# Two-layer conditioned decoder on eight cores: VectorE's gating product, GpSimd's norm work and the first chunks' gates in another order

### What is the reference?

```python
for l in range(2):
    mod = silu(c) @ ada_w[l] + ada_b[l]            # shift1, scale1, gate1, shift2, scale2, gate2
    h = rms_norm(x, norm1_g) * (1 + scale1) + shift1
    u_pool, r_q, r_k, r_v, r_g, g_q, g_k, g_v, g_a, g_g = split(h @ w_in)
    y_pool = causal_multiscale_pool(u_pool, pool_w, pool_scale)
    y_ret = silu(r_g) * head_rms(chunkwise_retention(rotary(r_q), rotary(r_k), r_v))
    la = log_sigmoid(g_a @ gla_wa2 + gla_ba) / 16  # the decay ("gates") of the gated attention
    # b = cumsum(la) in each chunk; queries times exp(b), keys times exp(-b), state times exp(b_last)
    y_gla = silu(g_g) * head_rms(chunked_gla(g_q, g_k, g_v, la)) * gla_norm_g
    x = x + gate1 * (concat(y_pool, y_ret, y_gla) @ w_out)
    h = rms_norm(x, norm2_g) * (1 + scale2) + shift2
    u = causal_depthwise_conv(h @ w_up, conv_w, conv_b)   # width 3, 2 x 2816 channels
    x = x + gate2 * ((silu(g) * a) @ w_down)              # a, g = split(u)
out = rms_norm(x, final_g)
```

### What does the change do?

Five things change.
1. VectorE's gating product (`v_qkg`) stands ahead of the output's multiplication (`v_y1`) in each iteration.
2. GpSimd waits for y (`v_y`) after the padded keys and before its norm work, in every iteration with a chunk to finish.
3. Chunk 1's gates move from iteration 0 into the prologue on TensorE, ScalarE and GpSimd: the logits go to bank 7 behind chunk 0's, chunk 0's cumulative sums go to bank 6, chunk 1's follow ahead of iteration 0.
4. VectorE's norm for the second block of each layer moves from iteration 0 to the end of iteration -1.
5. In layer 0's feed-forward part 22 of 24 rows of ada_t are done in the up loop and not 19. The other two stand at m = 5 in the first half, as before; in the second half they stand at m = 1, behind the w_down transfer for tile 4 and the next row of w_in, and not at m = 0. No line that issues a w_down transfer is itself changed.

```diff
+    def pool_gate(e, n):
+        e.wait_ge(a_sph.sem, n + 1); e.wait_ge(a_spb.sem, n + 1)
+        g_sp.up(e.tensor_tensor(spb, spb, sp3[:, 0, :, 0:48], ALU.subtract))
...
     def pool_iter(e, l, t):
-        if in_c(t):
-            e.wait_ge(a_sph.sem, n + 1); e.wait_ge(a_spb.sem, n + 1)
...
+        if in_c(t) and n != 1:
+            pool_gate(e, n)
...
             g_kp.up(ins)
+            if n == 0:
+                pool_gate(e, 1)
+        if in_t(t):
+            e.wait_ge(v_y.sem, g + 1)
...
     def pool_ffn(e, l):
-                if l == 0 and j < 19:
+                if l == 0:
                     pool_am(e, 24 * hf + j)
...
                     e.wait_ge(v_n2.sem, 6)
-                    for i in range(19, 24):
+                    for i in range(22, 24):
                         pool_am(e, i)
...
-                if r == 1 and m == 0:
-                    for i in range(43, 48):
+                if r == 1 and m == 1:
+                    for i in range(46, 48):
                         pool_am(e, i)
...
     def pe_begin(e):
         p_gl.up(e.matmul(ps[6][:, 256:448], gaT[:, 0:128], wa2b, start=True, stop=True))
+        p_gl.up(e.matmul(ps[7][:, 0:192], gaT[:, 128:256], wa2b, start=True, stop=True))
...
-        pe_cs(e, 0, ps[7], 0)
+        pe_cs(e, 0, ps[6], 256)
         pe_tr(e, 0)
...
         pe_proj(e, 1, 1792, 2176, 3, p_v)
+        e.wait_ge(v_tr.sem, 1)
+        pe_cs(e, 1, ps[6], 192)
...
     def pe_iter(e, l, t):
         if len(mods(l, t)):
-            e.wait_ge(v_mod.sem, 2)
+            e.wait_ge(v_mod.sem, 2); e.wait_ge(a_e1.sem, 2)
...
-            pe_cs(e, n, ps[6], 192)
+            if n != 1:
+                pe_cs(e, n, ps[6], 192)
...
+    def act_gate(e, n, gl):
+        e.wait_ge(p_gl.sem, n + 1); e.wait_ge(v_zero.sem, 1); e.wait_ge(g_sp.sem, 3 * n)
+        a_e1.up(e.activation(spb, gl.rearrange("p (h d) -> p h d", h=4), AF.Exp, scale=-1.0))
+        e.wait_ge(a_e1.sem, n + 1); e.wait_ge(p_cs.sem, n)
+        a_sph.up(e.activation(sp3[:, 0, :, 0:48], spb, AF.Ln, bias=onec, scale=1.0))
+        a_spb.up(e.activation(spb, spb, AF.Ln, bias=onec, scale=1.0))
...
     def act_iter(e, l, t):
                           ps[6][:, 0:256].rearrange("p (a x i) -> p a x i", a=2, x=2)))
+        if n == 0:
+            act_gate(e, 1, ps[7][:, 0:192])
...
     def act_ffn(e, l):
-                if l == 0 and 1 < j < 21:
+                if l == 0 and j > 1:
                     act_am(e, 24 * hf + j - 2)
...
     def dve_iter(e, l, t):
-        if t == -3 or (t >= 0 and ga_duo(t) is not None):
...
+        if t == -3 or (t > 0 and ga_duo(t) is not None):
+            dve_h(e, l, 0 if t == -3 else ga_duo(t))
...
             v_ss.up(e.tensor_reduce(ss, sqO.rearrange("p (h v) -> p h v", h=8), AX.X, ALU.add))
+        if in_c(t):
+            e.wait_ge(p_qkg.sem, n + 1); e.wait_ge(a_eb.sem, n + 1)
+            v_qkg.up(e.tensor_tensor(qkt[:, 8:16, 0:48], ps[4][:, 0:384] ...
         if in_t(t):
             e.wait_ge(a_rs.sem, g + 1)
             v_y1.up(...
-        if in_c(t):
-            e.wait_ge(p_qkg.sem, n + 1); e.wait_ge(a_eb.sem, n + 1)
-            v_qkg.up(...
...
             v_tr.up(ins)
+        if t == -1:
+            dve_h(e, l, 1)
```

More of the change, by code:

```diff
@@ L536, in pool_h2 @@
         g_h2.up(ins)
+    def pool_gate(e, n):
+        e.wait_ge(a_sph.sem, n + 1); e.wait_ge(a_spb.sem, n + 1)
+        g_sp.up(e.tensor_tensor(spb, spb, sp3[:, 0, :, 0:48], ALU.subtract))
+        e.wait_ge(g_sp.sem, 3 * n + 1)
+        g_sp.up(e.tensor_copy(sp3[:, 1, :, 0:48], spb))
+        e.wait_ge(g_sp.sem, 3 * n + 2)
+        g_sp.up(e.tensor_tensor(sp3[:, 2, :, 0:48], spb, sp3[:, 1, :, 0:48], ALU.subtract))
     def pool_iter(e, l, t):
@@ L777, in pe_iter @@
             e.wait_ge(v_tr.sem, nn(n))
-            p_gl.up(e.matmul(ps[6][:, 0:192], gaT[:, 128 * (c % 2):128 * (c % 2) + 128], wa2b, start=True, stop=True))
+            if n != 1:
+                p_gl.up(e.matmul(ps[6][:, 0:192], gaT[:, 128 * (c % 2):128 * (c % 2) + 128], wa2b, start=True, stop=True))
         if 13 <= t < 16:
@@ L1103, in act_iter @@
         n = 16 * l + c
-        if in_c(t):
[L1106 to L1113, removed]
+        if in_c(t) and n != 1:
+            act_gate(e, n, ps[6][:, 256:448] if n == 0 else ps[6][:, 0:192])
         if 13 <= t < 16:
@@ L1121, in act_iter @@
             e.wait_ge(p_cs.sem, n + 1); e.wait_ge(v_qkg.sem, n); e.wait_ge(g_R.sem, nn(n - 1))
-            cs = ps[7][:, 0:194] if n == 0 else ps[6][:, 192:386]
+            cs = ps[6][:, 256:450] if n == 0 else ps[6][:, 192:386]
             e.activation(ebn[:, 0:192], cs[:, 0:192], AF.Exp, bias=lnscc, scale=-1.0 / 16.0)
@@ L1216, in act_ffn @@
                 if l == 0:
-                    for i in range(19, 24):
+                    for i in range(20, 24):
                         act_am(e, i)
             elif l == 0:
-                for i in range(43, 48):
+                for i in range(44, 48):
                     act_am(e, i)
@@ L1390, in dve_wo, with dve_h @@
             v_x.up(e.scalar_tensor_tensor(xs, ps[4 + b][:, 256 * i:256 * i + 256], modT[:, l, 16 + m0 + i:17 + m0 + i], xs, ALU.mult, ALU.add))
+    def dve_h(e, l, du):
+        e.wait_ge(g_n1.sem, 8 * l + du + 1); e.wait_ge(p_gg.sem, nn(16 * l + 2 * du - 2)); e.wait_ge(p_ga.sem, nn(8 * l + du - 1))
+        for k in range(KC):
+            ins = e.tensor_scalar(hT[:, du % 2, k, :], xn[:, k, :], a12[:, l, 0, k:k + 1], modT[:, l, k:k + 1], ALU.mult, ALU.add)
+        v_h.up(ins)
     def dve_iter(e, l, t):
@@ L1428, in dve_iter @@
             v_ss.up(e.tensor_reduce(ss, sqO.rearrange("p (h v) -> p h v", h=8), AX.X, ALU.add))
+        if in_c(t):
+            e.wait_ge(p_qkg.sem, n + 1); e.wait_ge(a_eb.sem, n + 1)
+            v_qkg.up(e.tensor_tensor(qkt[:, 8:16, 0:48], ps[4][:, 0:384].rearrange("p (c d) -> p c d", c=8), ebn.rearrange("p (c d) -> p c d", c=8), ALU.mult))
         if in_t(t):
@@ L1432, in dve_iter @@
                                     rs8.rearrange("p (b h) -> p b h", b=2).unsqueeze(3).broadcast_to([128, 2, 4, 96]), ALU.mult))
-        if in_c(t):
-            e.wait_ge(p_qkg.sem, n + 1); e.wait_ge(a_eb.sem, n + 1)
-            v_qkg.up(e.tensor_tensor(qkt[:, 8:16, 0:48], ps[4][:, 0:384].rearrange("p (c d) -> p c d", c=8), ebn.rearrange("p (c d) -> p c d", c=8), ALU.mult))
         if in_t(t):
```

### Where does the old version spend its time?

The page is one execution under the profiler, slowest core; times in us unless marked ns, Lnnn a source line. Parts: engine busy times, 40 slices in busy tenths (PEclk is TensorE's granted clock), DMA queues, the critical chain, the costliest instruction groups (busy, mean ns, idle before and its releaser), DMA issues.

```text
span 1597.0 us, 29592 instructions; the slowest of 8 cores (1583.8 to 1597.0 us)
## 1 busy us (share of the span) xinstructions
PE 1470.5 (92%) x10154; PEld 849.7 (53%) x10239; DVE 991.5 (62%) x1368; ACT 822.8 (52%) x1419; POOL 811.7 (51%) x714
## 2 busy tenths in 40 slices
PE   0479999989999999999897999998999999999998
PEld 0357777764444444444345677776444444444457
DVE  6556776777777327776125677677777632777545
ACT  3365566655666317776116566664554420666432
POOL 3456665565776446776544555556334450334301
PEclk9989999999999999999999999999999999999999
DMA  9973441028767448774781000002644542644362
GB/s 278 187 177 68 77 78 15 2 45 166 155 150 153 81 107 151 150 154 94 134 159 44 2 2 1 2 2 41 103 76 73 79 88 44 109 76 74 48 170 107
DMA packets 40273, 148.60 MB, mean 93 GB/s; under 512 B 5568, under 2 KB 5824, under 8 KB 38208
## 3 DMA queue, kind: packets, MB, share of 16 engines
q0 software_dynamic: 26304, 90.31, 35.2%
q1 hardware_dynamic: 13392, 54.03, 10.5%
q10 hardware_dynamic: 432, 2.36, 0.4%
HBM read 228.58 MB, written 8.39 MB: 148 GB/s over the span
## 4 chain that ended last, share of the span: by engine, by line
PE 73%; DMA 8%; DVE 8%; issue 4%; ACT 4%; POOL 2%; DVEq 0%; ACTq 0%; SPq 0%; POOLq 0%
PE ps L945 35%; PE ps L735 12%; PE ps L965 11%; PE ps L744 5%; PE ps L1024 3%; DMA arena<-w_up 2%; DMA arena<-w_in 2%; DMA arena<-ada_w 2%; DVE arena L1406 1%; PE ps L722 1%; DMA arena<-w_down 1%; DVE arena L1428 1%; PE ps L730 1%; DVE arena L1424 1%; DMA arena<-ada_t 1%
## 5 line engine op out<-in xcount | busy, mean ns | idle before, releaser
L945 PE MATMUL ps<-arena 128*128 128x512 bf16 x2728 | 598.8, 380 | 7.0 <-DMA arena<-w_up 2.7
L945 PEld LDWEIGHTS ps<-arena 128*128 128x128 bf16 x2784 | 272.0, 98 | 333.0 <-issue 5.4
L614 POOL TENSOR_TENSOR arena<-arena 128x1024 bf16<-128x1024 f32 x88 | 207.2, 2354 | 275.2 <-ACT arena L1249 275.2
L1490 DVE SCALAR_TENSOR_TENSOR arena<-ps,arena 128x1023 f32<-128x1023 f32 x176 | 225.7, 1283 | 149.7 <-ACT arena L1241 149.6
L735 PE MATMUL ps<-arena 128*128 128x384 bf16 (+1 forms) x1736 | 297.6, 325 | 1.4 <-ACT arena L1125 1.1
L1491 DVE SCALAR_TENSOR_TENSOR arena<-ps,arena 128x1022 f32<-128x1022 f32 x176 | 225.5, 1281 | 18.4
L735 PEld LDWEIGHTS ps<-arena 128*128 128x128 bf16 x1736 | 166.2, 99 | 89.8 <-issue 8.0
L1241 ACT ACTIVATE arena<-ps,arena 128x1022 f32<-128x1022 f32 (+1 forms) x176 | 212.1, 1205 | 0.2 <-issue 0.2
L965 PE MATMUL ps<-arena 128*128 128x512 bf16 x904 | 201.6, 381 | 6.5 <-DMA arena<-w_down 4.9
L1510 DVE SCALAR_TENSOR_TENSOR arena<-ps,arena 128x512 f32<-128x512 f32 (+2 forms) x80 | 50.7, 642 | 219.2 <-PE ps L965 157.0
L965 PEld LDWEIGHTS ps<-arena 128*128 128x128 bf16 x924 | 90.5, 98 | 114.2 <-issue 8.3
(11 more groups left out here) (189 smaller groups left out, 1895.7 us busy)
## 6 DMA issues: line engine op xcount, KB each, us to landing
arena<-w_up POOLq DMA_DIRECT2D x88, 512.0 KB, 6.5
arena<-ada_t SPq DMA_DIRECT2D x48, 512.0 KB, 4.1
arena<-w_down POOLq DMA_DIRECT2D x32, 704.0 KB, 9.4
arena<-w_in POOLq DMA_DIRECT2D x16, 644.0 KB, 19.2
arena<-ada_w SPq DMA_DIRECT2D x16, 512.0 KB, 15.6
arena<-ada_w POOLq DMA_DIRECT2D x32, 256.0 KB, 6.7
outT<-arena SPq DMA_DIRECT2D x7, 1024.0 KB, 3.9
arena<-xT SPq DMA_DIRECT2D x6, 1024.0 KB, 7.1
```

The source lines that it names most:

```text
L614: g_act.up(e.tensor_tensor(actb[:, j, :], Y[:, j % 2, 0, :], Y[:, j % 2, 1, :], ALU.mult))
L945: ins = e.matmul(pair(u)[:, 512 * tb:512 * tb + 512], wu[:, J % 3, k, 128 * q:128 * q + 128], src[:, k, :], start=(k == 0), stop=(k == KC ...
L1490: chain(e, e.scalar_tensor_tensor(Yb[:, 1:1024], P[:, 0:1023], col(("cw", l), 44 + ch, 1), Yb[:, 1:1024], ALU.mult, ALU.add))
```

### What were the times without the change?

| | |
|---|---|
| Runs | 1595.59, 1596.03, 1849.3 us; median 1596.03 |
| Profiled execution | 1598.23 us; span of its slowest core, core 4, 1597.0 us |
| Spans of the 8 cores | 1583.8 to 1597.0 us |
| Busy, core 4 | PE 92%, DVE 62%, ACT 52%, POOL 51% |
| Chain that ended last | PE 73%, DMA 8%, DVE 8%, issue 4%, ACT 4%, POOL 2% |
| Layer 0 mixer, feed-forward | to about 360 us, to 832 us |
| Layer 1 mixer, feed-forward | to about 1118 us, to the end |

### Faster or slower?

The changed kernel takes **1582.95 us** (median of 5 runs, 1580.11 at the lowest), the kernel before 1596.03 on the same chip (5 runs, 1593.78 at the lowest). In some executions of any kernel the cores of one or both dies are granted a lower clock and take longer, so kernels are compared without these: three executions against four here, and in the experiments, on a chip whose cores 0 to 3 had a granted clock of about 0.94 in nearly every execution, cores 4 to 7 alone, in the executions in which these had 0.97 or more. By the three and the four the medians are 1581.82 and 1595.81, **14.0 us** apart. The gain is 4.8 less than the 18.8 forecast; the time lies in the range, at the upper edge of the forecast case.

The account below looks back on a forecast made before the run. TensorE, busy for 92% of the span, bounds the kernel; time is won only where it stands still or runs at the lower clock. 6.4 + 3.4 + 9.0 = 18.8 us off 1596.0 gives 1577.2; range 1570 to 1588.

Parts of the forecast that it names:

- the forecast case: Whole kernel: the sum of the terms comes true, 1571 to 1583 us, chance 0.60.
- The w_down transfer: Layer 0's second down stage: tile 4's 4.9 us wait and 1.5 of low clock go; 6.4 us, bounds 0 and 6.4.
- rival 1: Down stage bound by transfers: the wait returns at tile 5 or 6, or layer 1's first projection; 1583.6, chance 0.13.
- Chunk 1's gates in the prologue: Iterations 0 and 1: projection and transposes start earlier; gain 3.4 us, bounds 1.6 and 4.5.
- Gating ahead of the multiplication: Mixer iterations: the transposes' waits for the gating product go; 9.0 us = 2.9 + 0.9 + 3.4 + 1.8, bounds 0 and 9.7.
- Y comes 0.5 earlier: Iterations with a norm block: gating fits ahead of the multiplication, so y comes 0.5 us earlier.
- the 0.68 us per norm iteration: Iterations with a norm block: the transposes' wait for the gating product, 0.68 us in each, is gone.
- GpSimd's wait: GpSimd's queue behind the padded keys: norm work starts at 978.2 to 978.3 instead of 978.63; cost 0.
- a key copy could hold y: Every iteration: by the port lock, copies just ahead of y could hold it some 0.6 us; sum still 18.8.
- 2 and 3 (y becomes the wait): Rival 2: slip from about 1.6 us loses the 9.0, 1586.2, chance 0.11. Rival 3: slip beyond 2 us, 1613, chance 0.04.
- above 2 us: Sign of being wrong: waits of line 895 for y (line 1438) above 2 us would show rival 2 or 3.
- line 662 waiting for ada_w in iteration 1: Sign of being wrong: TensorE waits for the modulation weights in iteration 1, forecast as maybe 0.3 us late.

Follow-up runs that it names:

- experiment 2: The changed kernel with GpSimd's wait for y taken out, against the changed kernel: 1643.2 us, 62 us slower.

### Why was the prediction right or wrong?

**The w_down transfer: right.** Forecast 6.4, measured 6.4 alone and 5.2 to 6.05 within the change, on the slowest core; the wait did not come back at a later tile (rival 1). The forecast priced core 4. A core that waited 1.5 us wins less, so the mean has 4.1; as the metric is the slowest core, the forecast's choice was the right one. From the end of layer 0's up loop to layer 1's first scores core 4 took 99.3 us before and 92.8 after, 6.6 less.

**Chunk 1's gates in the prologue: the step that failed.** Iteration 0 went as forecast. The rows of the changed kernel's core 4 answer to the earlier trace rows: the gates are through at 85.0, the projection starts at 90.07 (forecast 90.4), the copy of u ends at 93.64 (94.1), the transposes start at 94.15 (94.3):

```profile
84.47 0.55 POOL L544 TENSOR_TENSOR arena<-arena 128x192 bf16<-128x192 f32 x1
88.36 0.43 SPq L404 DMA_DIRECT2D arena<-xT  x1
90.07 2.33 PE L745 MATMUL ps<-arena 128*128 128x256 bf16 x16
91.43 1.66 POOL L482 DMA_DIRECT2D arena<-ada_w  x3
93.27 0.37 ACT L1150 CAST arena<-ps 128x256 bf16<-128x256 f32 x1
94.15 0.61 PE L732 MATMUL ps<-arena 128*128 128x128 bf16 x8 [1.52 <-ACT arena L1150]
100.61 0.34 PE L669 MATMUL ps<-arena 128*128 128x1 bf16 x8 [1.85 <-DMA arena<-ada_w]
101.86 0.34 PE L669 MATMUL ps<-arena 128*128 128x1 bf16 x8 [0.92 <-DMA arena<-ada_w]
103.15 0.34 PE L669 MATMUL ps<-arena 128*128 128x1 bf16 x8 [0.94 <-DMA arena<-ada_w]
```

The failing sentence is "In iteration 1 the modulation weights, whose transfers go out only when GpSimd is through its state product, may come 0.3 us late": the term measured 3.7 on core 4 and 1.8 to 3.7 over the 8 cores, and with the stall comes a clock of 0.50 from 104 to 106, in the windows of the same core:

```profile
104.00:106.00 2.00, 2.00 (x25) 1.83 (x23) 0.72 (x2) 0.00 (x0) 1.33 (x4) 0.50 0.92 293
```

The prediction does not say what the 0.3 was worked out from. It fits the time from issue to use in the kernel before, 8.0 us: 91.43 + 8.0 is 99.5, some 0.2 behind 102.65 less the 3.4 forecast. The two rows there:

```profile
94.62 1.66 POOL L482 DMA_DIRECT2D arena<-ada_w  x3
102.65 0.74 PE L662 MATMUL ps<-arena 128*128 128x1 bf16 x24
```

All 24 matmuls ran there without a wait, so the last transfer landed in 8 us or less. In the changed kernel the same transfers are issued 3.2 us earlier, only 3.1 us behind the 1 MB of x's block 3 (88.36), and the last lands 11.7 us after issue, at 103.15, no earlier than it was in use before (102.65). With the 1 MB sent later it lands in 8.5 (101.31 - 92.86). So here the time from issue to landing depended on what else was in flight, and a forecast that carries it over takes it as the transfer's own. The two are issued by different engines; the Trainium skill (DMA: Bandwidth & Descriptors, Issuing engines are not separate DMA queues) says that transfers run on the same 16 DMA engines whoever starts them, and the moved transfer's effect agrees with it. In the kernel before, the 1 MB had a lead of 7.5 us (it was issued at 87.16), in the changed one 3.1. So 3.4 became 1 to 1.7 alone by the ends of the executions, and nothing beside the gating order, which wins time ahead of the same transfers. The sign that the forecast named for the step, the mixer's steady part starting 3.4 us earlier, did not come either: chunk 3's scores stand at 138.5 us and not at 141.0 as the mean of the cores, 2.5 earlier with the gating order's gain in it.

**Gating ahead of the multiplication: the right sum by wrong places.** 9.0 was forecast, 8.1 measured for the slowest core and 7.4 for the mean. "Y comes 0.5 earlier" and the 0.68 us per norm iteration "is gone" failed. The rows of the kernel before that follow the last of the earlier trace rows (gating product, y, the addition's second half), and then an instance of the changed kernel in layer 1, both on core 4:

```profile
993.13 0.55 DVE L1435 TENSOR_TENSOR arena<-ps,arena 128x384 bf16<-128x384 f32 x1
993.59 0.95 DVE L1438 TENSOR_TENSOR arena<-arena 128x768 bf16<-128x768 f32 x1
...
994.46 0.87 DVE L1390 SCALAR_TENSOR_TENSOR arena<-ps,arena 128x256 f32<-128x256 f32 x2
```

```profile
973.10 3.63 PE L745 MATMUL ps<-arena 128*128 128x384 bf16 x24
976.92 0.55 DVE L1446 TENSOR_TENSOR arena<-ps,arena 128x384 bf16<-128x384 f32 x1
977.66 0.64 POOL L580 COPY arena<-arena 128x192 bf16<-128x192 bf16 x2 [1.74 <-DVE arena L1446]
977.91 0.96 DVE L1449 TENSOR_TENSOR arena<-ps,arena 128x768 f32<-128x768 f32 x1 [0.44 <-ACT arena L1147]
978.65 0.61 PE L732 MATMUL ps<-arena 128*128 128x128 bf16 x8
979.18 0.96 DVE L1453 TENSOR_TENSOR arena<-arena 128x768 bf16<-128x768 f32 x1 [0.31 <-DVE arena L1449]
980.05 0.87 DVE L1403 SCALAR_TENSOR_TENSOR arena<-ps,arena 128x256 f32<-128x256 f32 x2
981.17 0.40 PE L726 MATMUL ps<-arena 128*32 128x256 bf16 x8 [0.62 <-DVE arena L1403]
```

The gating product runs while VectorE would wait, as forecast (976.92), and the transposes wait no more. But the gating used to lie between y1 and y. Without it y, which needs y1's result, stands 0.31 us idle: from y1's start to y's it takes 1.27 us, where it took 1.34 with the gating product between (993.59 - 992.25). So y and the addition behind it come 0.07 earlier and not 0.5, and TensorE, which is 0.68 earlier, meets `pe_ga`'s bank still held and waits 0.62. Layer 1's middle gave 0.7 instead of 3.4. The question "what is late next" was asked of the transposes of y only, which have 1.3 us to spare, and not of the adaptation product ahead of them. Layer 0's late part and layer 1's end gave 1.7 and 1.4 and not 2.9 and 1.8. What filled part of the hole was layer 0's first chunks: line 722 waited 2.3 us for the gating product there too, the forecast had no term for it in this part, and the order alone took 2.3 off them. Layer 1's start gave its 0.9.

**GpSimd's wait: right** as far as the traces tell: in layer 1's middle neither TensorE nor VectorE has a wait for GpSimd in the changed kernel, and it is needed, as without it 62 us are lost. The norm work is held no longer than before, as forecast: the padded keys ended 2.8 us after y1's start (978.63 - 975.84), and y ends 2.2 after it now (979.18 + 0.96 - 977.91). The rule of the Trainium skill (SBUF — State Buffer, SBUF: two separate sides), with which the prediction feared that a key copy could hold y, did not strike there: the two copies ran from 977.66 to 978.30, beside y1, and were through before y began.

**The rivals.** 2 and 3 (y becomes the wait) did not occur as written: y's transposes wait in 4 of 32 iterations, 2.1 us in all and up to 1.0, where the kernel before has 1.7; the sign "above 2 us" was set so near to what was there already that it was passed without meaning. What happened is their relative, one step further down VectorE's queue. Of the signs named, the clock and w_down came as said; line 751's waits in iteration 0 are gone; line 722's waits for the gating product fell from 13.3 to 3.2, not under 3; "line 662 waiting for ada_w in iteration 1", named as a sign of being wrong, is just what was seen.

**The balance**, slowest core: 18.8 forecast; order and prologue together brought 7.25 and not 12.4, w_down 5.2 to 6.05 and not 6.4. That is 12.5 to 13.3 on the chip of the experiments, and 14.0 was measured on that of the result, within its interval of about 12 to 16. The time came into the forecast case with two of its three terms off in their mechanism, one of them with nearly the right size: that part of the agreement is luck.

What stays open: the ends of the executions differ by more than a part's gain (0.95 for the prologue alone has an interval of 3.8), so which part gives the last one or two us is known from the stages only, and these come from one execution of each kernel.

### What carries over to other kernels?

Where a wait is removed on the bounding engine, go down the list of all that it does until the next point where it has slack, and ask of each operation what it hangs on; an operation that seemed idle filler between two dependent ones may have covered the latency between them. A gain ahead of a transfer is worth only what the transfer's landing allows: look at what else is in flight when it is issued, and move the large one that isn't urgent. Time the parts alone and together: parts that sum to 15.5 and give 12.5 may meet somewhere, and a table by stage, over all cores that can be compared, says where.

### What did the runs show of the hardware?

An operation of VectorE (y) that reads what the one before it (y1) wrote started 0.31 us after that one's end (977.91 + 0.96 to 979.18), while an independent one, the addition behind y, is recorded as starting 0.09 before it (980.05 against 979.18 + 0.96). An operation of VectorE with both inputs in SBUF, begun 0.39 us after a 4.51 us product of GpSimd, lasted 4.94 us instead of 0.96 (experiment 2), while the same product beside operations with an input in PSUM left them as they are (the changed kernel, core 4; 1.22 us is the usual length of line 1417):

```profile
996.43 4.52 POOL L590 TENSOR_TENSOR arena<-arena 128x2048 f32<-128x2048 f32 x1 [1.57 <-DVE arena L1453]
...
999.40 1.22 DVE L1417 TENSOR_TENSOR arena<-ps,arena 128x1024 bf16<-128x1024 f32 x1 [0.77 <-PE ps L780]
```

Three 256 KB transfers took 8.5 us from first issue to last use with a 1 MB transfer of another engine issued behind them, and 11.7 when it had been issued 3.1 us ahead of them.
